# Attention values stream past the weights, the mask is added by a matmul, and GpSimd makes no low parts

## What was changed

Four things are changed in the attention, and one in the split of weights. The product of a head takes the transposed attention weights as the stationary operand and streams the values past them, for the high and then the low part of the weights, so that 16 matmuls of 128 columns stand for 8 of 256 and token rows come out; the sums over the values' two parts are taken four heads at a time, and the first reduction and the transpose of each head are gone. The causal mask is added in PSUM by a matmul of an identity with the mask, instead of by DVE. The low part of q lies on 128 rows, as the high part, instead of 64. DVE makes all low parts of weights, the nine pieces of POOL with the rest. On DVE the pieces of the second memory-key units come ahead of the scan of a head instead of behind it.

```diff
 
-def lo_on_pool(u, j):
-
-    if u == U_K2 + 3:
-        return j == 0
-    return j == 1 and u < U_FF and (u == U_V2[0] or u > U_K2 and u % 2 == 1 and u not in (U_V2[1], U_V2[3]))
-
-
-def hi_count(u, j):
...
+    ident_r = misc("identity_r", [P, P], F32R)
     ONES = misc("ones", [P, P], F32R)
     h_at = misc_at[0]
     H = misc("h", [P, D])
 
+    neg_raw = nc.alloc_sbuf_tensor_at("causal_neg_f32", [P, P], F32, offset=misc_at[0])
     Q_HI = misc("q_T_hi", [P, 2, HEADS // 2, P], F32R)
-    Q_LO = nc.alloc_sbuf_tensor_at("q_T_lo", [P, HEADS // 2, P], F32R, offset=h_at)
+    Q_LO = nc.alloc_sbuf_tensor_at("q_T_lo", [P, 2, HEADS // 2, P], F32R, offset=h_at)
     U = misc("u_gated", [P, HALF])
     GV = misc("gate_v", [P, HALF])
     Q = U
     O = GV
-    XO = misc("attn_out_parts", [P, P])
     RM = misc("mem_rstd_rows", [P, N_MEM])
     SMALL = misc("gains_and_bias", [P, 5 * KC + GROUPS])
...
-    def weight_lo(eng, u, j):
-
-        eng.wait_ge(w_hi, hi_count(u, j))
-        eng.tensor_tensor(piece(W_LO, u, j), piece(W_RAW, u, j), f32(piece(W_HI, u, j)), ALU.subtract).then_inc(
-            w_lo_pool if lo_on_pool(u, j) else w_lo_dve, 1)
-
-    def weights_lo(eng, *units, pool=False):
+    def weight_lo(dve, u, j):
+
+        dve.wait_ge(w_hi, piece_count(u, j))
+        dve.tensor_tensor(piece(W_LO, u, j), piece(W_RAW, u, j), f32(piece(W_HI, u, j)), ALU.subtract).then_inc(w_lo, 1)
+
+    def weights_lo(dve, *units):
         for u in units:
             for j in range(pieces(u)):
-                if lo_on_pool(u, j) == pool:
-                    weight_lo(eng, u, j)
+                weight_lo(dve, u, j)
...
@@ -442,11 +430,11 @@
         def _(pool):
             pool.memset(ident[:, :], 0.0).then_inc(made, 1)
             pool.memset(NEGH, -0.5).then_inc(made, 1)
-            pool.memset(NEGM[:, :], 0.0).then_inc(made, 1)
+            pool.memset(neg_raw[:, :], 0.0).then_inc(made, 1)
             pool.wait_ge(made, 3)
             pool.affine_select(out=ident[:, :], in_=ident[:, :], compare_op=ALU.not_equal, fill=1.0, base=0,
                                pattern=[[-1, P]], channel_multiplier=1).then_inc(made, 1)
-            pool.affine_select(out=NEGM[:, :], in_=NEGM[:, :], compare_op=ALU.is_gt, fill=NEG, base=0,
+            pool.affine_select(out=neg_raw[:, :], in_=neg_raw[:, :], compare_op=ALU.is_gt, fill=NEG, base=0,
                                pattern=[[-1, P]], channel_multiplier=1).then_inc(made, 1)
...
@@ -484,7 +472,6 @@
                 pool.wait_ge(sig, 2 * h + 2)
                 pool.tensor_tensor(BETA[h % 3][:, 0:SEQ - 1], BETA[h % 3][:, 0:SEQ - 1], M[h % 2][:, 1:SEQ], ALU.mult).then_inc(weighed, 1)
 
-            weights_lo(pool, U_K2 + 1, pool=True)
             pool.wait_ge(wsp_in, 16)
             pool.affine_select(out=WSP[:, :, :], in_=WSP[:, :, :], compare_op=ALU.is_ge, fill=0.0, base=0,
                                pattern=[[0, GROUPS], [-1, P]], channel_multiplier=1).then_inc(wsp_masked, 1)
...
@@ -494,13 +481,9 @@
                     rstd(RSM, SSM, D, m_summed, MB)
                 if h == 1:
                     rstd(RGV, SGV, P, gv_summed, 1)
-                if h == 5:
-                    weights_lo(pool, U_K2 + 3, pool=True)
             rstd(RO[:, 0:4], SO[:, 0:4], HD, o_summed, 1)
             rstd(RA, SA, P, a_summed, 1)
-            weights_lo(pool, U_V2[0], U_OUT_A, pool=True)
             rstd(RO[:, 4:8], SO[:, 4:8], HD, o_summed, 2)
-            weights_lo(pool, U_OUT_B + 1, U_CQ + 1, pool=True)
 
             def row_rstd(r, n):
...
@@ -511,7 +494,6 @@
                 pool.tensor_tensor(HR[n], HR[n], NEGH[:, 0:1], ALU.pow).then_inc(rstd_made, 1)
 
             row_rstd(r1, 0)
-            weights_lo(pool, U_CQ + 3, U_CO + 1, U_CO + 3, pool=True)
             row_rstd(r2, 1)
...
@@ -522,6 +504,8 @@
             act.dma_start(SMALL[:, :], small).then_inc(small_in, 16)
             act.wait_ge(made, 5)
             act.activation(ONES[:, :], ident[:, :], ACT.Copy, bias=1.0, scale=0.0).then_inc(made, 1)
+            split_hi(ident_r[:, :], ident[:, :]).then_inc(masks_made, 1)
+            split_hi(NEGM[:, :], neg_raw[:, :]).then_inc(masks_made, 1)
             act.wait_ge(small_in, 16)
...
@@ -596,7 +580,7 @@
                 return PS[:, 4 + 2 * (h % 2):6 + 2 * (h % 2), :].rearrange("p b n -> p (b n)")
 
             def one_minus_betas(h):
-                act.wait_ge(z_masked, h + 1)
+                act.wait_ge(z_done, h + 1)
                 if h >= 2:
...
@@ -905,19 +889,14 @@
             values_lo(3)
             dve.wait_ge(q_hi, 1)
             for odd, rows in enumerate(head_rows):
-                last = split_lo(Q_LO[rows, :, :], blocks(PS[rows, 1, :]), Q_HI[rows, odd, :, :])
+                for both in head_rows:
+                    last = split_lo(Q_LO[both, odd, :, :], blocks(PS[rows, 1, :]), Q_HI[rows, odd, :, :])
             last.then_inc(q_lo, 1)
             weights_lo(dve, U_U, U_U + 1)
             values_lo(4)
             weights_lo(dve, U_GVB)
             values_lo(5)
             weights_lo(dve, U_K2, U_K2 + 1)
-            def mask(h):
-
-                b = 5 + 2 * (h % 2)
-                dve.wait_ge(z_done, h + 1)
-                nc.vector.tensor_tensor(PS[:, b, tok(3)], PS[:, b, tok(3)], NEGM[:, :], ALU.add).then_inc(z_masked, 1)
-
             def scan(h):
 
...
@@ -929,17 +908,11 @@
                     dve.wait_ge(at_hi, 2 * h + b + 1)
                     split_lo(A_T[h % 2][:, 1, halves[b]], PS[:, b, :], A_T[h % 2][:, 0, halves[b]]).then_inc(at_lo, 1)
 
-            def join_tokens(h):
-
-                dve.wait_ge(pv_done, h + 1)
-                if h >= 1:
-                    dve.wait_ge(ot_done, h)
-                nc.vector.tensor_reduce(XO[:, :], PS[:, 2, 0:2 * P].rearrange("p (a t) -> p t a", a=2), AX.X, ALU.add).then_inc(xo_done, 1)
-
-            def join_values(h):
-
-                dve.wait_ge(ot_done, h + 1)
-                nc.vector.tensor_reduce(O[:, tok(h, HD)], PS[:, 2, 2 * P:3 * P].rearrange("p (a d) -> p d a", a=2), AX.X, ALU.add).then_inc(o_done, 1)
+            def join_values(half):
+
+                dve.wait_ge(pv_done, 4 * half + 4)
+                nc.vector.tensor_reduce(O[:, quarts[half]].rearrange("p (h d) -> p h d", d=HD),
+                                        PS[:, 2, :].rearrange("p (h a d) -> p h d a", a=2, d=HD), AX.X, ALU.add).then_inc(o_done, 1)
...
@@ -954,13 +927,9 @@
                 v = tile.rearrange("p (g d) -> p g d", g=n)
                 nc.vector.tensor_tensor(v, v, wide(r, tile.shape[1] // n), ALU.mult).then_inc(done, 1)
 
-            dve.wait_ge(made, 5)
-            mask(0)
-            mask(1)
             scan(0)
             scan(1)
             values_lo(6)
-            mask(2)
             for k in range(KC):
                 dve.wait_ge(m_hi, k + 1)
                 split_lo(MEM_LO[:, k, :], MEM_RAW[:, k, :], MEM_HI[:, k, :], gain(G_MEM, k)).then_inc(m_lo, 1)
...
@@ -993,29 +962,25 @@
                 if h < 4:
                     mem_keys_lo(h)
                 a_lo(h)
-                if h >= 1:
-                    join_tokens(h - 1)
+                if h == 4:
+                    join_values(0)
                 if h == 6:
                     group_sum(SA, SQG[:, :], GROUPS, a_sq, 1, a_summed)
                 if h >= 6:
                     mem_keys_lo(h - 2)
-                if h + 2 < HEADS:
-                    scan(h + 2)
                 if h == 1:
                     dve.wait_ge(vn_hi, 1)
                     split_lo(VN[:, 1, :], GV[:, :], VN[:, 0, :]).then_inc(vn_lo, 1)
-
-                    dve.wait_ge(vn_lo, 1)
-                if 1 <= h < 7:
-                    join_values(h - 1)
-                if h + 3 < HEADS:
-                    mask(h + 3)
+                if h in (1, 2):
+                    weight_lo(dve, U_K2 + 2, h - 1)
+                if h in (4, 5):
+                    weight_lo(dve, U_K2 + 3, h - 4)
+                if h + 2 < HEADS:
+                    scan(h + 2)
                 if h == 0:
                     group_scale(GV[:, :], RGV, GROUPS, RSTD_GV, gv_scaled)
                     dve.wait_ge(wide_turned, 3)
                     nc.vector.tensor_copy(RM[:, :], PS[:, 2, quarts[0]]).then_inc(rows_copied, 1)
-                if h == 4:
-                    weight_lo(dve, U_K2 + 3, 1)
                 if h == 5:
...
@@ -1023,23 +988,21 @@
                         nc.vector.scalar_tensor_tensor(U[:, tok(g)], PS[:, 3, tok(g)], SMALL[:, 5 * KC + g:5 * KC + g + 1], U[:, tok(g)],
                                                        ALU.add, ALU.mult).then_inc(gated, 1)
                     group_sum(SO[:, 0:4], SQO[:, quarts[0]], 4, o_sq, 1, o_summed)
-                if h in (1, 2):
-                    weight_lo(dve, U_K2 + 2, h - 1)
                 if h == 6:
                     group_scale(O[:, quarts[0]], RO[:, 0:4], 4, RSTD_O0, o_scaled)
                     group_scale(U[:, :], RA, GROUPS, RSTD_A, a_scaled)
```

(70 more changed lines are left out.)

## The computation

```python
# mixer, on RMS-normed x: two groups of heads side by side
proj = xn @ w_in
u, gv = gelu(proj[..., :512]), gelu(proj[..., 512:1024])
q, k, v = proj[..., 1024:]                      # 8 heads of 64
a_out = head_rms(u * (tril(w_spatial) . rms_norm(gv) + b))
# stick-breaking attention, strictly causal (s < t)
z = q.k / sqrt(64)
A[t, s] = sigmoid(z_ts) * prod_{s<j<t} (1 - sigmoid(z_tj))
b_out = head_rms(A @ v)
h = x + (concat(a_out, b_out) * head_norm_g) @ w_out
# cross-attention into the memory, then a squared-ReLU MLP
k2, v2 = rms_norm(mem) @ w_ckv
h = h + softmax(rms_norm(h) @ w_cq . k2 / 16) @ v2 @ w_co     # 4 heads of 256
h = h + relu(rms_norm(h) @ w_ff1)**2 @ w_ff2
y = rms_norm(h)
```

## Where the time went without the edit

| what | value |
|---|---|
| median of 3 runs | 363.78 us (362.74 to 363.95) |
| the profiled execution | 363.5 us; span of its slowest core, core 4, 361.8 us |
| spans of the 8 cores | 354.6 to 361.8 us |
| granted TensorE clock, mean by core | 0.979 to 0.992 |
| busy share of core 4's span | PE 92%, DVE 76%, ACT 65%, POOL 22% |
| chain that ended last | PE 61%, DVE 17%, DMA 8%, ACT 6% |
| 150 to 190 us (heads of the attention), busy | PE 34.19, DVE 38.93, ACT 23.11, POOL 17.87 of 40 us; clock 0.96; DMA share 0.35 |
| 190 to 240 us (after it), busy | PE 48.28, DVE 36.04, ACT 33.12, POOL 12.35 of 50 us; clock 1.00; DMA share 0.84 |

### Profiler output for the unedited kernel

One profiled execution on the slowest core, in us unless ns is written; L12 is line 12 of the kernel. 1 busy time (PEld: TensorE's weight loads), 2 busy tenths in 40 slices (PEclk: granted clock), 3 DMA queues, 4 the chain that ended last, 5 costly groups with the idle time before them and its releaser, 6 DMA issues.

```text
span 361.8 us, 4509 instructions; the slowest of 8 cores (354.6 to 361.8 us)
## 1 busy us (share of the span) xinstructions
PE 334.0 (92%) x1714; PEld 276.9 (77%) x1714; DVE 276.1 (76%) x303; ACT 233.8 (65%) x319; POOL 79.4 (22%) x64
## 2 busy tenths in 40 slices
PE   4999599999999999987899899999897999999993
PEld 3688278888887788866798698898685888888882
DVE  1789968983455789999994678866958988977863
ACT  3779505553757667575643677868669977797542
POOL 2458420000003082344731227004140000000001
PEclk9999989999999999989999999999998999999998
DMA  6998200634555330156109959938999999999801
GB/s 117 253 221 239 104 0 3 232 116 151 198 199 184 129 127 2 15 217 224 69 2 278 332 207 322 363 127 298 285 328 341 348 349 337 347 347 341 341 0 58
DMA packets 19558, 73.72 MB, mean 204 GB/s; under 512 B 1616, under 2 KB 9808, under 8 KB 11600
## 3 DMA queue, kind: packets, MB, share of 16 engines
q1 hardware_dynamic: 19392, 73.41, 61.3%
q10 hardware_dynamic: 144, 0.02, 0.1%
HBM read 72.90 MB, written 0.52 MB: 203 GB/s over the span
## 4 chain that ended last, share of the span: by engine, by line
PE 61%; DVE 17%; DMA 8%; ACT 6%; SPq 3%; issue 2%; POOL 1%; POOLq 0%; DVEq 0%; ACTq 0%
PE ps L1172 19%; PE ps L1174 18%; PE ps L1173 18%; DMA w_raw<-weights 8%; DVE w_lo L352 6%; DVE one_minus_beta L925 4%; PE ps L1178 2%; ACT w_hi L324 2%; DVE xT_lo L330 2%; SPq L411 2%; DVE a_T L329 2%; SPq L407 1%; ACT xT_hi L325 1%; ACT x_squares L540 1%; DVE u_gated L955 1%
## 5 line engine op out<-in xcount | busy, mean ns | idle before, releaser
L352 DVE TENSOR_TENSOR w_lo<-w_raw,w_hi 128x1024 fp32r<-128x1024 f32 (+2 forms) x87 | 140.6, 1648 | 27.4 <-ACT w_hi L324 27.4
L324 ACT ACTIVATE w_hi<-w_raw 128x1024 fp32r<-128x1024 f32 (+2 forms) x96 | 117.5, 1270 | 16.6 <-DMA w_raw<-weights 16.5
L352 POOL TENSOR_TENSOR w_lo<-w_raw,w_hi 128x1024 fp32r<-128x1024 f32 x9 | 22.7, 2523 | 106.6 <-ACT w_hi L324 106.6
L1172 PE MATMUL ps<-w_hi,h_T 128*128 128x512 f32 x80 | 33.0, 413 | 2.7 <-DVE w_lo L352 2.2
L1173 PE MATMUL ps<-w_lo,h_T 128*128 128x512 f32 x80 | 31.8, 397 | 0.0
L1174 PE MATMUL ps<-w_hi,h_T 128*128 128x512 f32 x80 | 31.8, 397 | 0.0
L1172 PE MATMUL ps<-w_hi,xT_hi 128*128 128x512 f32 x80 | 31.6, 395 | 0.0
L1174 PE MATMUL ps<-w_hi,xT_lo 128*128 128x512 f32 x80 | 31.2, 390 | 0.0
L1173 PE MATMUL ps<-w_lo,xT_hi 128*128 128x512 f32 x80 | 31.1, 389 | 0.0
L330 DVE SCALAR_TENSOR_TENSOR xT_lo<-xT,gains_and_bias,xT_hi 128x512 fp32r<-128x512 f32 x16 | 21.8, 1398 | 9.1 <-POOL x_square_sums L455 6.1
L1172 PE MATMUL ps<-xT_hi,w_hi 128*128 128x512 f32 x60 | 24.3, 405 | 2.9 <-DVE xT_lo L330 2.3
(11 more groups left out here) (218 smaller groups left out, 792.4 us busy)
## 6 DMA issues: line engine op xcount, KB each, us to landing
w_raw<-weights SPq DMA_DIRECT2D x58, 1024.0 KB, 9.8
xT<-xt SPq DMA_DIRECT2D x16, 256.0 KB, 8.2
w_raw<-weights SPq DMA_DIRECT2D x8, 256.0 KB, 8.8
w_raw_A<-weights SPq DMA_DIRECT2D x1, 1024.0 KB, 5.0
w_raw_B<-weights SPq DMA_DIRECT2D x1, 1024.0 KB, 4.9
memT<-mem_t SPq DMA_DIRECT2D x1, 1024.0 KB, 5.0
mem_rows<-mem_rows SPq DMA_DIRECT2D x1, 1024.0 KB, 6.0
h<-x_own SPq DMA_DIRECT2D x1, 512.0 KB, 10.7
```

What stands on the lines that cost most here:

```text
L324: return nc.scalar.activation(out, src, ACT.Copy)
L352: eng.tensor_tensor(piece(W_LO, u, j), piece(W_RAW, u, j), f32(piece(W_HI, u, j)), ALU.subtract).then_inc(w_lo_pool if lo_on_pool(u, j) el ...
L1172: mm(out, s_hi, m_hi, start=first, stop=False)
```

## On the chip

Change in run time: -1.4%.

The changed kernel takes 358.36 us (median of 4, 357.63 to 359.20) beside 363.37 us of the kernel before on the same chip: a ratio of 0.9857, 95% interval 0.983 to 0.9885, 5.0 us faster. Executions in which a disturbed state of the chip, which strikes any of these kernels, slowed some of the cores are left out, save that the trace of the kernel with GpSimd's pieces back is of one, read on the four cores that it spared.

A forecast was written before the change was run, and what follows sets the result against it. The prediction took VectorE to be the limit in the attention's heads, with TensorE idle 5.8 us from 150 to 190 us. Some 5 us back from 363.8 gives 358.8 us, range 354.5 to 363.5.

The forecast's parts named there:

- VectorE limits the heads, and TensorE's idle time ends at its results: Between 150 and 190 us VectorE is busy 38.93 of 40 us; most of TensorE's 5.8 us idle ends at VectorE results.
- A piece on GpSimd holds VectorE up by 1.9 us, about as long as VectorE needs to make one, so moving it costs little net: In the heads, three low-part pieces move to VectorE at little net cost; a scan beside GpSimd's piece took 4.18 us, not 2.27.
- The pieces behind the attention: Behind the attention VectorE has 14 us of slack in 50, enough for the other five pieces.
- Some 5 of the 5.8 us of waits come back by taking the reductions away: In the heads, no reduction and transpose precede the next product; some 5 us back, and all that follows moves ahead.
- The narrow matmuls cost up to 1 us a head, mostly given back by the transposes and the low half of the logits on full rows: In the heads' product, twice as many narrow matmuls cost TensorE up to 1 us more a head, mostly given back.
- The strongest way to end slower: Narrow matmuls cost the full 1 us over eight heads, added pieces delay scans, no waits saved: about 367 us; slower 0.15.

## Afterwards

### Why the prediction was right on the time and wrong on its cause

The kernel was forecast at 358.8 us, 5 faster, and took 358.36. The main cause of the gain is the step that the prediction set at about nothing: taking the low parts of weights off GpSimd, with VectorE's new order. In the kernel before, with that part alone, the time fell from 365.0 to 360.8 us (ratio 0.9884, interval 0.9855 to 0.9913), about four fifths of the whole change's 0.9857; with the nine pieces put back on GpSimd in the changed kernel and the new order kept, the time was 364.73 us (one execution), where the kernel before takes 364.4 to 365.4 on that chip.

- **VectorE limits the heads, and TensorE's idle time ends at its results: right, but VectorE's busy time was taken for its own work.** VectorE was busy 38.93 of 40 us in the second half of the heads and TensorE 34.19; after the change it is 33.46 and 38.24, and the waits at the two reductions and at the scaling (5.8 us) are gone, though 2.4 us at low parts of weights came. Of the 38.93 us some 7 are time by which GpSimd stretched VectorE's operations on core 4, an estimate from four of them: beside GpSimd's pieces a scan took 4.18 us for 2.27 and the scaling 2.86 for 0.69, and beside its weighing two pieces of weights took 2.85 each for 1.22.
- **A piece on GpSimd holds VectorE up by 1.9 us, about as long as VectorE needs to make one, so moving it costs little net: the step that failed.** The 1.9 us were read rightly from one scan (one that was held on four of the eight cores), but the other side was not read: VectorE makes a piece in 1.22 us where nothing holds it. Nor was TensorE's wait at the scaling of the gated group followed back: in the kernel before the scaling ran beside GpSimd's pieces and took 2.86 us, and TensorE waited 1.67 us for it; with the pieces alone moved it takes 0.69, and of that wait 0.7 us is left on core 4, behind another operation. With GpSimd's pieces back in the changed kernel, two of them held VectorE for 4.4 us (a scaling of 2.85 us for 0.69, a piece of 3.41 for 1.22). So a piece on GpSimd in a crowded stretch costs VectorE more than the piece itself, and moving it from there to VectorE saves VectorE time. The pieces behind the attention were counted as harmless and were a gain too: from the first residual sum to the last one before the MLP the time fell from 56.1 to 54.0 us, and to 54.1 with only the pieces moved.
- **Some 5 of the 5.8 us of waits come back by taking the reductions away: the size failed.** The two waits at the reductions make 4.1 us, and no reason was given for the rest. With the old product put back into the changed kernel the time was 361.0 us, so the new product is worth some 1.8 us. In that kernel TensorE waits 5.5 us on core 4 at the second reductions, but their removal is paid with longer matmuls.
- **The narrow matmuls cost up to 1 us a head, mostly given back by the transposes and the low half of the logits on full rows: right, and weightier than it was put.** A head's product went from 1.03 us (8 matmuls of 256 columns, 153.68 to 154.71 in the timeline) to 1.81 (16 of 128, 139.75 to 141.56), 0.78 more; a head's logits from 1.66 us to 1.04, 0.62 less. With q's low part on 64 rows again the changed kernel took 363.5 us: TensorE was busy in all of the time from 115 to 155 us, and the stretch between the logits took 48.7 us, against 47.5 before the change. Against the kernel that only took the pieces off GpSimd (360.8 us on the same chip) that is a loss of nearly 3 us, for the new product and the mask's matmul with the long logits. The strongest way to end slower had been put there, in the narrow matmuls; the full rows are what paid for them. (Its 367 us is not what its terms add up to: 363.8 and 1 us for each of eight heads make 371.8.)
- **The longer split of q was not in the sum.** It has four operations of 2.80 us together instead of two of 1.39, and TensorE waits 1.25 us for a low part of weights behind them, a wait that is not there with q's low part on 64 rows again.
- **TensorE's clock was not in the sum, and a cost of its own does not show.** In the kernel before, five cores fell to the lower of its two levels (1.2 GHz, half of the other) for some us between 155 and 170 us, core 4 from 158 us on, behind a microsecond in which TensorE was busy 0.36; in the changed kernel core 2 alone did, between 165 and 175. On four of the five it fell ahead of a scan that GpSimd's piece then held, and these four took 73.9 to 74.0 us from the first logits to the last matmul of the product; on the fifth it fell when that scan had begun, which was not held, and this core took 72.1, as the three cores that stayed at 1.00 (72.0 to 72.1). Whether the lower clock is what brought scan and piece together is not shown.
- **The mask moved no time**: with VectorE adding it again the ratio was 0.9855.

So the time came out near by luck, by two errors against each other: the reductions were given 5 us and brought some 1.8, and 4 us of GpSimd's pieces were left out. The parts don't add up, since two limits stand side by side. The shorter logits alone in the kernel before gave 1.1 us, because VectorE was the limit then; in the changed kernel, where VectorE has room and the new product fills TensorE, the same part is worth 4.2.

What stays open is how the 4.2 us are spread over the nine pieces and VectorE's new order: they came together, and neither a piece nor the move in the old order was tried alone. The new order has a share by the traces (VectorE's pieces take 1.22 us in it where two took 2.85 beside GpSimd's weighing), but with the pieces back on GpSimd it saved nothing.

### What to carry to other kernels

Work put on GpSimd to spare VectorE is to be priced by what VectorE loses while it runs: look in the timeline for VectorE's operations that stretch beside it, and compare with what VectorE needs for the work itself (here 2.2 us lost for 1.22 us saved). Where two engines are both near full, one part taken out shows what it carries in the finished kernel, and one part put in alone shows which limit was the first; the two can differ nearly fourfold, as for the logits (4.2 and 1.1 us). A matmul on half the rows between ones on all rows is no cheaper: it cost 0.43 us for 0.23 on full rows.

### What the runs showed of the hardware

GpSimd and VectorE, each with an operation that reads two operands from SBUF, ran one after the other rather than side by side: VectorE's scan begun at 158.60 us behind a GpSimd piece that ran from 157.90 to 160.28 ended at 162.43, 2.15 us after GpSimd, and undisturbed it takes 2.28. Where the scan began first, as on four cores of the kernel before, it took 2.3 us and GpSimd's piece 4.4 for 2.4. A reduction that reads one operand, from PSUM, took 0.69 us beside the same piece, and 0.68 without one. The Trainium skill, page "SBUF — State Buffer", section "SBUF: two separate sides", calls the port pair that the two engines share "an exclusive lock, not a bandwidth split", held for the whole instruction; the trace agrees, with these numbers.

Weight loads ran ahead of the running matmul where both used 128 rows, and not where 64 and 128 rows took turns: 0.43 us from matmul to matmul there, 0.23 otherwise, and the difference is about the 0.18 us of a load. The Trainium skill, page "TensorE: Matmul & The Clock Gate", section "Step-by-step: what each phase is for", has loads pulled ahead of matmuls in flight when the row groups don't conflict or the load goes to the background weight buffer; the 128-row rows agree with the second, and the alternating ones, whose rows overlap, show no load pulled ahead.

A matmul of 128 columns, with its weight load, was hardly shorter than one of 256: 16 of them took 1.81 us and 8 wide ones 1.03, that is 0.11 and 0.13 us each.
